# A decoder step on one core: VectorE's list in the feed-forward loop takes the weight remainder ahead of the gate product

## The chip, the core and the metric

The kernel runs on one core of a Trainium2 chip. Five engines with lists of their own work side by side: TensorE (PE) multiplies, VectorE (DVE) and ScalarE (ACT) do the elementwise work, GpSimd (POOL) a little of it, SyncE (SP) issues most of the loads. Each engine executes its list in order, and semaphores are all that ties the lists together. The metric is device time in microseconds (us), lower is better.

## The reference

One inference step of a two-layer decoder. 288 columns run through it together: 256 positions of a prompt and 8 samples of 4 positions. Each layer is a mixer (attention, a gated recurrence and a short convolution behind one input projection), a cross attention and a gated feed-forward block. What the change touches is the feed-forward block:

```python
def conv_ffn(x, g, w_up_l, cw, w_down_l, prev):
    u = rmsnorm(x, g) @ w_up_l                 # 1024 -> 2 x 2816
    u, new = causal_dwconv(u, prev, cw)        # width 3, along the positions
    a, b = jnp.split(u, 2, axis=-1)
    return (jax.nn.silu(a) * b) @ w_down_l, new
```

Everything is in float32.

## The kernel before

Columns of the activations lie along the free axis, channels on the 128 partitions. A product in float32 is made of three products in a rounded format (fp32r): every operand is split into a rounded part ("hi") and the remainder ("lo" = operand minus hi), and PE adds hi x hi, hi x lo and lo x hi (lines 1206, 1207, 1208). ACT makes each hi by a copy into the rounded type, DVE makes each lo by a subtraction. So no weight can be multiplied before both engines have been over it.

The up projection of a layer is cut into 22 chunks (FT). Chunk i holds 128 channels of the half `a` and 128 of the half `b`; its weights are 128 partitions x 2048 elements, loaded into one of four slots of a ring (SP waits until PE is done with the chunk four loads earlier). For each chunk:

- ACT, step `round` (line 1092): hi of the weights, two chunks ahead of PE. DVE, step `rest` (line 1624): their remainder, written over the loaded weights. PE waits for it (`w_lo`) before a chunk's first product.
- PE, step `up` for a = 0, 1: 24 matmuls each, 48 a chunk. DVE takes each result out of PSUM (lines 1897, 1898), ACT scales a copy for the convolution's first tap (line 1136) and keeps the last columns (line 1138).
- DVE, step `convolve`: the other two taps for both halves (line 1906, four instructions, with a drain behind each pair). ACT then makes the silu of half a (line 1150).
- DVE, step `gate` (lines 1915 and 1916): silu times half b, which is the tile hT[i] of the down projection's input; its second instruction signals `h_tile`. ACT, same step (line 1154): hi of that tile, signals `h_hi`. DVE, step `h_rest` (line 1629): its remainder, signals `h_lo`.

The down projection makes two output tiles at a time, from weights in three parts: tiles 0 to 7, 8 to 15 and 16 to 21 of hT. Before each part PE waits for the part's weights and for the `h_lo` of its tiles.

The order of all this is written out by hand in `layer_schedule`: one list of steps, from which each engine takes those it has a part in. There is no scheduler behind it. In turn i of the loop the list says `h_rest` of i-2, `round` of chunk i+2, `up` of i (a), `convolve` of i-1, `up` of i (b), `pads` of i+1 (ACT only, line 1145), and then `gate` of i-1 and `rest` of chunk i+2. On ACT the turn ends with the copy of line 1154, and the next turn begins with the `round` of the chunk after. Names in the rows: `ring` is the weight ring, `ring_r` its remainder, `keysT_r` and `vals_r` hold the rounded weights, `mix_r`, `XG_r` and `rawk_r` the split activations, and `phase` holds every activation buffer of the stage, with hT in it (`phase_r`: its hi and lo).

Of the kernel before, what the change touches and what calls it, by code (L numbers as in the profile page):

```python
# [139 lines left out]
def layer_schedule(l):  # L140
# [5 lines left out]
    def a(who, step, *args):  # L146
        s.append((step, args, who))
# [193 lines left out]
    for i in range(FT):  # L341
        if i >= 2:
            a("op", "h_rest", i - 2)
        ahead = ("up", i + 2) if i + 2 < FT else ("down", i + 2 - FT)
        if i:
            a("op", "round", *ahead, l)
        a("D", "up", i, 0)
        if i:
            a("op", "convolve", i - 1)
        a("D", "up", i, 1)  # L350
        if i + 1 < FT:
            a("op", "pads", i + 1)
        if i:
            a("op", "gate", i - 1)
            a("op", "rest", *ahead, l)
        if i == 0:
            a("D", "ssq", 2)
    a("op", "h_rest", FT - 2)
# [42 lines left out]
class Banks:  # L401


    def __init__(self):
        self.steps = [(-1, *x) for x in PROLOGUE]
        for l in range(DEPTH):
            self.steps += [(l, *x) for x in layer_schedule(l)]
        self.steps += [(DEPTH, *x) for x in EPILOGUE]
        self.emptying_steps = emptied_order(self.steps)
        fills = [x for x in self.steps if x[3] != "op"]  # L410
        self.of = {x[:3]: n for n, x in enumerate(fills)}
        emptied = {}
        for who, steps in (("A", self.steps), ("D", self.emptying_steps)):
            own = [x for x in steps if x[3] == who]
            emptied.update({x[:3]: (who, n + 1) for n, x in enumerate(own)})
        self.before = [emptied[x[:3]] for x in fills]
# [1528 lines left out]
```

## Time and profile before

| | |
|---|---|
| median of 3 runs | 958.0 us (955.32 to 958.16) |
| the profiled execution | 956.8 us, of which the span is 955.1 us |
| mean granted TensorE clock | 0.955 |
| PE busy over the span | 915.8 us (96%) |
| DVE busy over the span | 639.5 us (67%) |
| ACT busy over the span | 455.0 us (48%) |
| up projection, first layer | about 273 to 414 us of the span |
| up projection, second layer | about 732 to 873 us |

The span runs from the first to the last instruction of the program. Shares of busy time are means over stages that differ; the up projection is read by itself, from a window of its own, below. A start in a timeline row is in us from the span's start, and the number in brackets at its end is how long the engine had been idle, with what ended the wait.

### The profile page before, as it was taken

The numbers are of one execution on the slowest core, as the hardware profiler recorded it, in microseconds if no ns is written. First come the engines' busy times: TensorE is split into PE (matmuls) and PEld (weight loads), VectorE is DVE, ScalarE is ACT, GpSimd is POOL, SyncE is SP. The second block draws the span as 40 slices with busy tenths as digits, with TensorE's granted clock in tenths as the row PEclk, the third lists the DMA queues.
The fourth block names the chain that finished last, engine by engine and source line by source line (L and its number), as shares of the span: only waits on it lengthen the run. The fifth ranks groups of instructions, "written<-read, shape, count | busy, mean of one in ns | idle before, by whom it ended". The sixth has DMA issues, their size and how long they took to land.

```text
span 955.1 us, 17339 instructions
## 1 busy us (share of the span) xinstructions
PE 915.8 (96%) x6566; PEld 861.7 (90%) x6566; DVE 639.5 (67%) x1296; ACT 455.0 (48%) x896; POOL 133.1 (14%) x237
## 2 busy tenths in 40 slices
PE   5889999998999999999989999999899999999996
PEld 4889988996789999999989989899768999999996
DVE  4567863673378999974455786456436899998543
ACT  4452541434457666653444254234344766665332
POOL 1412310242000000000241231005210000000001
PEclk9989998899689999999999999989978999999999
DMA  8654631196236556555556554108641665565432
GB/s 256 185 133 142 179 90 46 56 255 183 63 89 174 153 160 176 175 161 175 152 142 165 167 169 124 45 18 224 182 134 51 170 173 153 160 177 162 157 123 67
DMA packets 209405, 137.68 MB, mean 144 GB/s; under 512 B 23475, under 2 KB 202203, under 8 KB 209323
## 3 DMA queue, kind: packets, MB, share of 16 engines
q1 hardware_dynamic: 199904, 111.11, 41.3%
q0 software_dynamic: 8288, 22.85, 8.3%
q10 hardware_dynamic: 1131, 2.62, 0.8%
q8 instruction: 53, 0.87, 0.4%
q14 instruction: 29, 0.24, 0.1%
HBM read 131.11 MB, written 5.44 MB: 143 GB/s over the span
## 4 chain that ended last, share of the span: by engine, by line
PE 91%; DVE 3%; DMA 2%; ACT 2%; issue 1%; ACTq 0%; DVEq 0%; SPq 0%
PE banks L1206 21%; PE banks L1207 21%; PE banks L1208 21%; PE banks L1384 3%; PE banks L1466 2%; PE banks L1474 2%; PE banks L1349 2%; PE banks L1306 2%; PE banks L1201 2%; PE banks L1434 2%; PE banks L1300 1%; PE banks L1362 1%; DMA ring<-in_w_in 1%; PE banks L1316 1%; PE banks L1415 1%
## 5 line engine op out<-in xcount | busy, mean ns | idle before, releaser
L1208 PE MATMUL banks<-mix_r,ring_r 128*128 128x288 f32 x1008 | 300.2, 298 | 0.0
L1208 PEld LDWEIGHTS banks<-mix_r,ring_r 128*128 128x128 f32 x1008 | 193.5, 192 | 0.0
L1206 PE MATMUL banks<-mix_r,ring_r 128*128 128x288 f32 x480 | 151.1, 315 | 9.8 <-ACT keysT L921 3.7
L1207 PE MATMUL banks<-XG_r,keysT_r 128*128 128x288 f32 x384 | 113.3, 295 | 0.0
L1092 ACT CAST ring_r<-ring 128x1024 fp32r<-128x1024 f32 x60 | 62.4, 1046 | 101.8 <-DMA ring<-in_w_in 76.1
L1206 PEld LDWEIGHTS banks<-mix_r,ring_r 128*128 128x128 f32 x480 | 93.8, 196 | 16.5 <-issue 9.2
L1207 PE MATMUL banks<-XG_r,ring_r 128*128 128x288 f32 x352 | 107.2, 305 | 0.0
L1624 DVE TENSOR_TENSOR ring_r<-ring,keysT_r 128x2048 fp32r<-128x2048 f32 (+1 forms) x36 | 80.2, 2228 | 37.2 <-ACT keysT_r L1092 37.2
L1208 PE MATMUL banks<-phase_r,ring_r 128*128 128x288 f32 x352 | 103.4, 294 | 0.0
L1207 PE MATMUL banks<-XG_r,vals_r 128*128 128x288 f32 x320 | 94.4, 295 | 0.0
L1906 DVE SCALAR_TENSOR_TENSOR phase<-phase,fpar 128x304 f32<-128x304 f32 x176 | 86.1, 531 | 3.9 <-ACT phase L1136 0.6
L1206 PE MATMUL banks<-mix_r,keysT_r 128*128 128x288 f32 x288 | 86.0, 299 | 0.0
L1624 DVE TENSOR_TENSOR ring_r<-ring,vals_r 128x2048 fp32r<-128x2048 f32 (+1 forms) x32 | 71.0, 2220 | 18.8 <-ACT vals_r L1092 18.8
L1624 DVE TENSOR_TENSOR ring_r<-ring,ring_r 128x1024 fp32r<-128x1024 f32 x60 | 74.9, 1249 | 12.7 <-ACT ring_r L1092 12.3
L1092 ACT CAST keysT_r<-ring 128x2048 fp32r<-128x2048 f32 (+1 forms) x36 | 66.7, 1859 | 25.1 <-DMA ring<-in_w_down 25.0
L1136 ACT ACTIVATE phase<-phase,fpar 128x304 f32<-128x304 f32 x88 | 48.4, 551 | 58.7 <-DVE phase L1898 58.7
L1207 PEld LDWEIGHTS banks<-XG_r,keysT_r 128*128 128x128 f32 x384 | 72.1, 188 | 0.2
L1206 PE MATMUL banks<-mix_r,vals_r 128*128 128x288 f32 x240 | 71.0, 296 | 0.0
L1207 PEld LDWEIGHTS banks<-XG_r,ring_r 128*128 128x128 f32 x352 | 69.6, 198 | 0.2
L1092 ACT CAST vals_r<-ring 128x2048 fp32r<-128x2048 f32 (+1 forms) x32 | 59.3, 1854 | 19.5 <-DMA ring<-in_w_down 19.5
L1208 PEld LDWEIGHTS banks<-phase_r,ring_r 128*128 128x128 f32 x352 | 66.6, 189 | 0.0
L1207 PEld LDWEIGHTS banks<-XG_r,vals_r 128*128 128x128 f32 x320 | 60.1, 188 | 0.0
(301 smaller groups left out, 2015.0 us busy)
## 6 DMA issues: line engine op xcount, KB each, us to landing
ring<-in_w_up SPq DMA_DIRECT2D x88, 512.0 KB, 5.2
ring<-in_w_in SPq DMA_DIRECT2D x36, 512.0 KB, 4.3
ring<-in_w_down SPq DMA_DIRECT2D x16, 1024.0 KB, 5.2
ring<-in_w_down SPq DMA_DIRECT2D x8, 768.0 KB, 4.8
rawk<-in_cache_k POOLq DMA_DIRECT2D x32, 128.0 KB, 2.8
vals<-in_cache_v POOLq DMA_DIRECT2D x32, 128.0 KB, 2.5
ring<-in_w_in SPq DMA_DIRECT2D x16, 256.0 KB, 4.1
rawk<-in_cache_mem_k POOLq DMA_DIRECT2D x16, 256.0 KB, 4.7
```

The lines of the kernel that those rows point to most:

```text
L1092: nc.scalar.copy(hi_part[:, 0:tiles * width], both[:, 0:tiles * width]).then_inc(w_hi, 1)
L1136: ac(yab[i % 2][ab][:, 0:304], uab[i % 2][ab][:, 0:304], ACT.Identity, scale=fpar[:, 3 * l, c:c + 1]).then_inc(s["u_c0"], 1)
L1201: last = mm(out_[:, 0:N], w[:, k, cols], xg(l, stage, k), start=k == 0, stop=k == KT_D - 1)
L1206: mm(out_, hi_w, hi_x, start=start, stop=False)
L1207: mm(out_, hi_w, lo_x, start=False, stop=False)
L1208: return mm(out_, lo_w, hi_x, start=False, stop=stop)
L1306: last = mm(o[:, P * c:P * c + P], mg[:, k, P * t:P * t + P], w[:, k], start=k == 0, stop=k == KT_D - 1)
L1349: last = mm(o[:, 0:256], qs[:, P * b:P * b + P], keysT[:, p, b], start=b == 0, stop=b == 7)
L1384: last = mm(o[0:n, at:at + n // 2], hk[r, p, c], q, start=True, stop=True)
L1434: last = mm(o[64 * p:64 * p + 64, 0:256], qs[:, 576 * p + 64 * b:576 * p + 64 * b + 64], keysT[:, p, b], start=b == 0, stop=b == 7)
L1624: v.tensor_tensor(lo[:, cols], both[:, cols], hi_part[:, cols].bitcast(F32), ALU.subtract).then_inc(w_lo, 1)
L1906: last = v.scalar_tensor_tensor(out=y[ab][:, 0:304], in0=uab[i % 2][ab][:, w:304 + w], scalar=fpar[:, 3 * l + w, c:c + 1], in1=y[ab][:, 0: ...
```

## The change

Two lines of the hand-written order change places: in turns 1 to 21 of the loop the step `rest` of the chunk two on stands ahead of the step `gate` of the chunk before. `gate` has a part on DVE and on ACT, `rest` has one on DVE alone, so only DVE's list differs; the lists of PE, ACT, POOL and SP are the same, instruction by instruction. Nothing is added or taken away.

```diff
         if i + 1 < FT:
             a("op", "pads", i + 1)
         if i:
+            a("op", "rest", *ahead, l)
             a("op", "gate", i - 1)
-            a("op", "rest", *ahead, l)
         if i == 0:
             a("D", "ssq", 2)
     a("op", "h_rest", FT - 2)
```

DVE's list in the first layer, from the second `up` of a turn to the second `up` of the next, before (line 1915 and 1916 are `gate`, 1624 is `rest`, 1629 is `h_rest` of the tile that this same `gate` has made, 1897 and 1898 are `up`, 1906 is `convolve`; the words in brackets are the semaphores that an instruction waits for):

```order
L1915 TENSOR_TENSOR phase<-phase 128x256 [waits u_silu]
L1916 TENSOR_TENSOR phase<-phase 128x32
L1624 TENSOR_TENSOR ring_r<-ring,keysT_r 128x2048 [waits w_hi]
L1629 TENSOR_TENSOR phase_r<-phase,phase_r 128x288 [waits h_hi]
L1897 TENSOR_TENSOR phase<-banks,Rn 128x256 [waits u_last,u_c0,filled]
```

and the same place now:

```order
L1624 TENSOR_TENSOR ring_r<-ring,keysT_r 128x2048 [waits w_hi]
L1915 TENSOR_TENSOR phase<-phase 128x256 [waits u_silu]
L1916 TENSOR_TENSOR phase<-phase 128x32
L1629 TENSOR_TENSOR phase_r<-phase,phase_r 128x288 [waits h_hi]
L1897 TENSOR_TENSOR phase<-banks,Rn 128x256 [waits u_last,u_c0,filled]
```

The 2048-wide subtraction stood between `gate` and `h_rest`; now nothing does.

DVE's list where the loop ends, now (the last turn, then the steps written behind the loop, which were not moved):

```order
L1624 TENSOR_TENSOR ring_r<-ring,vals_r 128x2048 [waits w_hi]
L1915 TENSOR_TENSOR phase<-phase 128x256 [waits u_silu]
L1916 TENSOR_TENSOR phase<-phase 128x32
L1629 TENSOR_TENSOR phase_r<-phase,phase_r 128x288 [waits h_hi]
L1906 SCALAR_TENSOR_TENSOR phase<-phase,fpar 128x304 [waits u_c0]
L1906 SCALAR_TENSOR_TENSOR phase<-phase,fpar 128x304 x3
L1915 TENSOR_TENSOR phase<-phase 128x256 [waits u_silu]
L1916 TENSOR_TENSOR phase<-phase 128x32
L1624 TENSOR_TENSOR ring_r<-ring,keysT_r 128x1536 [waits w_hi]
L1629 TENSOR_TENSOR phase_r<-phase,phase_r 128x288 [waits h_hi]
```

The first four rows have changed as above; the last `gate`, the remainder of the third part of the down weights and the last `h_rest` stand as they did.

ACT's list, before and now (1154 is the hi copy of the tile, 1092 the rounding of the next weights, 1136 the first tap of the next chunk):

```order
L1145 COPY phase<-ust 128x8x2 [waits u_conv]
L1145 COPY phase<-ust 128x8x2
L1154 CAST phase_r<-phase 128x288 [waits h_tile]
L1092 CAST keysT_r<-ring 128x2048 [waits loaded1]
L1136 ACTIVATE phase<-phase,fpar 128x304 [waits h_tile,emptied_by_dve]
```

No instruction of ACT has moved; what it waits for comes from DVE at another place of DVE's list.

## Rows read from the trace of the kernel before

**Rows 1.** The page: busy times of the engines, and the chain that ended last.
```profile
PE 915.8 (96%) x6566; PEld 861.7 (90%) x6566; DVE 639.5 (67%) x1296; ACT 455.0 (48%) x896; POOL 133.1 (14%) x237
...
PE 91%; DVE 3%; DMA 2%; ACT 2%; issue 1%; ACTq 0%; DVEq 0%; SPq 0%
```

**Rows 2.** Window of the first up projection: length, busy per engine (instructions), clock, DMA.
```profile
290.00:414.00 124.00, 124.00 (x932) 124.00 (x931) 115.34 (x236) 81.22 (x176) 0.00 (x0) 1.00 0.57 163
```

**Rows 3.** Timeline of DVE, chunk 5, one turn: start, duration, line, operation, idle before.
```profile
313.47 0.42 DVE L1897 TENSOR_TENSOR phase<-banks,Rn 128x256 f32<-128x256 f32 x1 [0.19 <-issue]
...
313.91 0.42 DVE L1915 TENSOR_TENSOR phase<-phase 128x256 f32<-128x256 f32 x1
314.24 0.19 DVE L1916 TENSOR_TENSOR phase<-phase 128x32 f32<-128x32 f32 x1
314.35 2.29 DVE L1624 TENSOR_TENSOR ring_r<-ring,vals_r 128x2048 fp32r<-128x2048 f32 x1
316.55 0.45 DVE L1629 TENSOR_TENSOR phase_r<-phase,phase_r 128x288 fp32r<-128x288 f32 x1
316.92 0.42 DVE L1897 TENSOR_TENSOR phase<-banks,Rn 128x256 f32<-128x256 f32 x1
...
317.35 2.03 DVE L1906 SCALAR_TENSOR_TENSOR phase<-phase,fpar 128x304 f32<-128x304 f32 x4
319.57 0.42 DVE L1897 TENSOR_TENSOR phase<-banks,Rn 128x256 f32<-128x256 f32 x1 [0.19 <-issue]
```

**Rows 4.** Timeline of DVE: second `up` of chunks 3, 17 and 18.
```profile
301.28 0.42 DVE L1897 TENSOR_TENSOR phase<-banks,Rn 128x256 f32<-128x256 f32 x1 [0.54 <-issue]
...
388.94 0.42 DVE L1897 TENSOR_TENSOR phase<-banks,Rn 128x256 f32<-128x256 f32 x1 [0.49 <-PE banks L1208]
...
395.34 0.42 DVE L1897 TENSOR_TENSOR phase<-banks,Rn 128x256 f32<-128x256 f32 x1 [0.49 <-PE banks L1208]
```

**Rows 5.** Timeline of ACT, chunk 3: the tile's hi copy and the rounding behind it.
```profile
302.60 0.43 ACT L1154 CAST phase_r<-phase 128x288 fp32r<-128x288 f32 x1
...
302.93 1.91 ACT L1092 CAST vals_r<-ring 128x2048 fp32r<-128x2048 f32 x1
```

**Rows 6.** Timeline where DVE's list ends the first layer's loop: DVE, then ACT.
```profile
414.54 0.42 DVE L1897 TENSOR_TENSOR phase<-banks,Rn 128x256 f32<-128x256 f32 x1 [0.49 <-PE banks L1208]
...
420.46 0.18 DVE L1916 TENSOR_TENSOR phase<-phase 128x32 f32<-128x32 f32 x1
...
424.20 0.45 DVE L1629 TENSOR_TENSOR phase_r<-phase,phase_r 128x288 fp32r<-128x288 f32 x1
...
420.68 0.43 ACT L1154 CAST phase_r<-phase 128x288 fp32r<-128x288 f32 x1 [0.61 <-DVE phase L1916]
```

**Rows 7.** Timeline of the first turns: DVE, ACT, and DVE in the second layer.
```profile
287.07 0.42 DVE L1897 TENSOR_TENSOR phase<-banks,Rn 128x256 f32<-128x256 f32 x1
...
289.15 0.43 DVE L1915 TENSOR_TENSOR phase<-phase 128x256 f32<-128x256 f32 x1 [1.56 <-ACT phase L1150]
...
291.80 0.45 DVE L1629 TENSOR_TENSOR phase_r<-phase,phase_r 128x288 fp32r<-128x288 f32 x1
...
284.91 1.90 ACT L1092 CAST vals_r<-ring 128x2048 fp32r<-128x2048 f32 x1
...
288.66 0.46 ACT L1150 ACTIVATE phase<-phase 128x304 f32<-128x304 f32 x1
...
753.33 0.42 DVE L1897 TENSOR_TENSOR phase<-banks,Rn 128x256 f32<-128x256 f32 x1 [0.19 <-issue]
```

**Rows 8.** Last matmul of the first down pair in either layer; DVE's last `h_rest`.
```profile
431.65 0.29 PE L1208 MATMUL banks<-phase_r,ring_r 128*128 128x288 f32 x1
...
890.14 0.29 PE L1208 MATMUL banks<-phase_r,ring_r 128*128 128x288 f32 x1
...
882.73 0.45 DVE L1629 TENSOR_TENSOR phase_r<-phase,phase_r 128x288 fp32r<-128x288 f32 x1
```

**Rows 9.** The page: loads of the up weights, count, KB each, us to landing.
```profile
ring<-in_w_up SPq DMA_DIRECT2D x88, 512.0 KB, 5.2
```

## The prediction

> **What bounds the kernel now.** I read the page first: PE is busy 96% of the span and 91% of the chain that ended last is PE, while DVE is busy 67% [rows 1]. By that page alone DVE has a third of its time to spare. But the share is a mean over stages, and the change is in one. So the second view is the window of the first up projection: in 124 us PE is busy for all 124.00, at a granted clock of 1.00 (its level of 2.4 GHz), and DVE for 115.34, which is 93% [rows 2]. The third view is DVE's timeline, for two beats. Late in the stage the second `up` of a chunk starts every 6.40 us (388.94, 395.34) and has waited for PE each time [rows 4]: PE's beat, 48 matmuls of 0.133 us. Earlier, the same place comes round after 319.57 - 313.47 = 6.10 us with no wait for PE [rows 3]: that is what DVE itself needs for a chunk, since it enters the stage late and is catching up. The reader is to see that PE bounds the stage, and that DVE's room is 6.40 - 6.10 = 0.30 us a chunk and no more.
>
> **What the change moves.** Nothing is added or removed, no load is moved, and the lists of PE, ACT, POOL and SP are the same. On DVE 21 remainders a layer, 42 in all, come ahead of 42 gate products.
>
> What is gained: the remainder of a chunk is ready one gate product earlier, 314.35 - 313.91 = 0.44 us [rows 3]. PE has had it about 3 us before its need: in the beat of 6.40 us the remainder for two chunks on ends 389.81 + 2.28 - 388.94 = 3.15 us behind the second `up`, and PE wants it about 6.1 us behind it. So that gain is worth nothing on the path.
>
> What is lost is a cover. `h_rest` needs ACT's hi copy of the tile, and that needs the second instruction of `gate`. Before, the 2.20 us of the remainder stood between them, and ACT's copy was done under it: for the gate of 302.05 ACT copied at 302.60 to 303.03 [rows 5], and `h_rest` came at 304.35 without a wait. Now `h_rest` stands right behind `gate`, so DVE has to wait for a round trip through ACT each time. Its price from rows: the second gate instruction ends 0.18 to 0.19 us after its start; ACT starts 0.04 us later (420.46 + 0.18 = 420.64, start 420.68), copies for 0.43 us [rows 6]; and the way back is 0.03 to 0.04 us (the silu ends at 288.66 + 0.46 = 289.12, the gate that waits for it starts at 289.15) [rows 7]. Without the wait the next instruction starts 0.10 us behind the second gate instruction (314.35 against 314.24) [rows 3]. So 0.18 + 0.04 + 0.43 + 0.04 - 0.10 = 0.59 us a chunk. ACT is free to take the copy at once: what stands ahead of it in its list has been done during the remainder. As bounds: if nothing but ACT's copy counted it would be 0.33 us (0.43 - 0.10), and if ACT's other small copies (0.31 us in its timeline) were still ahead it would be 0.90 us. I take 0.59, as each piece of it is a row for the same pair of engines.
>
> [...]
>
> So DVE's own beat becomes 6.10 + 0.59 = 6.69 us against PE's 6.40, and DVE falls back by 0.29 us a chunk. Now what that lag runs into, in the first layer.
>
> - Start. The first gate waits 1.56 us for ACT's first silu (ended 289.12) [rows 7]. The moved remainder fills that hole: its weights were rounded by 284.91 + 1.90 = 286.81, so it starts at 287.07 + 0.44 = 287.51, the gate at 289.71, and `h_rest` follows 0.34 + 0.69 = 1.03 us later at 290.74, against 291.80. That is 1.06 us gained, once a layer: the second `up` of chunk 2 moves from 294.82 (313.47 less three beats of 6.10 and the one pause below) to 293.76.
> - Pauses. At 301.28 DVE stands 0.54 us instead of 0.19 with nothing to wait for [rows 4]; the same 0.35 us shows in the PE-bound stretch as one beat of 6.45, then 6.35, eight chunks apart. I count three in each layer. Before they went into the room; now they count, 1.05 us a layer.
> - Loop. From chunk 2 to chunk 21 it is 19 beats: the second `up` of chunk 21 is at 293.76 + 19 x 6.69 + 1.05 = 421.92, against 414.54 [rows 6].
> - End. From there to the end of the last `h_rest` it took 424.20 + 0.45 - 414.54 = 10.11 us; one more round trip stands in it, so 10.70 us. The last `h_lo` is at 432.62 and PE can go on at 432.66.
> - PE. The third part of the first down pair, 36 matmuls, needs that `h_lo`. Its last matmul starts at 431.65 [rows 8], so the part begins at 431.65 - 35 x 0.133 = 427.0. PE comes 5.66 us late.
>
> On the way PE waits for weights first. Their lead is now some 2.9 + 0.4 us, less DVE's lag, which is 0.8 us at chunk 2 (293.76 against 414.54 - 19 x 6.40 = 292.94); with 0.29 a chunk and two pauses it is used up at about chunk 12; from there each chunk costs PE 0.3 us more, some 4.1 us by the second part of the down weights, and the last 1.6 us come at the third part, on `h_rest`. Behind that part the lead is there again: the next weights are loaded and rounded on PE's progress, so the rest of the layer is shifted, not stretched. Where this needs other work to be in time I looked for it: ACT's rounding of 1.91 us [rows 5] now starts behind the later copy and has 3.9 us until DVE wants it; a load lands in 5.2 us [rows 9] and is issued when PE has left the slot, which is earlier against DVE than before.
>
> The second layer repeats it: the third part begins at 890.14 - 4.65 = 885.49 [rows 8]; chunk 2 at 753.33 less the same kind of start (1.08 us) is 752.25 [rows 7]; 752.25 + 127.11 + 1.05 + 10.70 + 0.04 = 891.15, again 5.66 late. (The end stretch is the same 10.11 us: its `h_rest` ends at 882.73 + 0.45 = 883.18 [rows 8].)
>
> Sum: 2 x 5.66 = 11.3 us. The profiled execution took 956.8 us (span 955.1 and 1.7 around it), so 968.1 us. The median of the runs, 958.0 us, lies 1.2 above that execution and would give 969.3; I write 968.
>
> **Rivals.**
> 1. The wait costs less, or DVE's room is larger, than I take. The shift of a layer is 19 x (beat - 6.39): 6.39 is the beat at which 293.76 + 19 beats + 1.05 + 10.74 comes to 427.0. With the 8.66 us in which DVE is not busy in the window [rows 2] spread over its 19.4 chunks, the room is 0.45 us, the beat 6.40 + 0.59 - 0.45 = 6.54 us, and the time 956.8 + 2 x 2.8 = 962.4. For it: busy time is what the window measures. Against it: the 6.10 of [rows 3] is a beat without any wait for PE, and holds 0.19 us of idle time that does not go away. The Trainium skill, Perfetto Trace Analysis, section "Identifying the Most-Contended Engine", takes occupancy as a fair measure for Vector; by that rule this rival would be the forecast, and the 6.10 us of the trace disagree with it.
> 2. Not slower: the lag never reaches PE. The mechanism is DVE's lead: 2.3 us at the third down part (427.0 against 424.65), about 3 us at each chunk's weights, and the 1.06 us won at the start. It decides at a beat of 6.39 us, a wait of 0.29 us or less. Then PE starts no matmul later than before, and the time is 956.8 us. For it: PE has never waited in the stage. Against it: ACT's copy alone takes 0.43 us. That the change has no effect at all would end here too, but the two lists differ at 42 places.
> 3. Slower by more: the stops take PE's clock to its lower level, 1.2 GHz. If that held for the third down part of both layers, 36 matmuls of 0.133 us each would take twice as long: 2 x 4.8 us, 977.7 us. Against it: stops of 0.3 us a chunk are short, and the clock in the window is 1.00.
> 4. Faster: the 1.06 us of the first turns reach PE in both layers, 954.7 us. Nothing speaks for it, since PE does not wait for DVE there.
>
> **Numbers.** Forecast 0.74, its own range 965 to 972 (the pauses hidden in the new wait would take off 2.1, a way of 0.1 us more each time would add some 4). Rival 1 0.11, rival 2 0.09, rival 3 0.04, rival 4 0.02. The range goes down to 961, so that most of rival 1 is in, and up to 973; rivals 2 to 4 stay outside. A wait of 0.33 or 0.90 us, the outer bounds, would give about 958 and 981 (beats of 6.43 and 7.00 us, by the formula of rival 1). A measurement of this kernel tells 0.3%, some 2.9 us, from no change: slower by more 0.88 (forecast, rivals 1 and 3), within 0.10 (rival 2 and a part of rival 4), faster 0.02.
>
> **What would show it.** DVE's timeline has, ahead of 21 `h_rest` of a layer, an idle time of about 0.5 us ended by ACT's line 1154; the second `up` comes every 6.69 us and has stopped waiting for PE; the first gate no longer waits 1.56 us. PE shows waits ended by DVE's line 1624 from about chunk 12 on, of about 0.3 us, and one of about 1.6 us ended by line 1629, in each layer; the window from 290 us on is no longer full for PE. I am wrong if DVE still waits for PE at line 1897 late in the stage, if the idle time ahead of line 1629 is well under 0.3 us, or if PE's stops are ended by anything but these two lines.

## The result, and the profile after

| | before | after |
|---|---|---|
| median of 4 runs | 957.2 us (955.3 to 958.2) | 968.3 us (965.9 to 970.0) |
| ratio | | 1.0116 (1.0087 to 1.0146) |
| the profiled execution, its span | 956.8, 955.1 us | 970.0, 968.3 us |

The change made the kernel 1.2% slower, 11.1 us on the medians. The profiled execution of after is the slowest of its four; what it has over the 11.1 us lies outside the stage, as the last table of this section shows.

First the page of after: the span, and the chain of work that ended last, by engine and by line.

```profile
span 968.3 us, 17339 instructions
...
PE 73%; DVE 16%; ACT 4%; DVEq 3%; issue 2%; DMA 1%; ACTq 0%; SPq 0%
PE banks L1206 15%; PE banks L1207 15%; PE banks L1208 15%; DVE ring_r L1624 7%; DVE phase L1906 4%; PE banks L1384 3%; DVEq L1910 3%; PE banks L1466 2%; PE banks L1474 2%; PE banks L1349 2%; PE banks L1306 2%; PE banks L1201 2%; PE banks L1434 2%; PE banks L1300 1%; PE banks L1362 1%
```

In [rows 1] the chain was 91% PE and 3% DVE. Now DVE has 16% of it, led by the weight remainder (line 1624), and the drains of the convolution (line 1910, DVE's queue) stand in it by name. Busy shares do not tell it: DVE is busy 66% of this span, against 67%.

The same window as [rows 2], columns as there:

```profile
290.00:414.00 124.00, 122.76 (x906) 120.76 (x905) 109.09 (x219) 76.20 (x169) 0.00 (x0) 1.00 0.58 162
```

PE does 906 matmuls in it where it did 932, at the same granted clock of 1.00 (2.4 GHz). Its busy time is down by 1.2 us only: a matmul is drawn 0.29 us long and one starts every 0.133 us, so that most of a short stop is covered by the drawing. And DVE, which now bounds the stage, is less busy than before.

One early turn of DVE in the timeline of after (start, duration, line, idle before), to be held against [rows 3]:

```profile
309.74 0.42 DVE L1897 TENSOR_TENSOR phase<-banks,Rn 128x256 f32<-128x256 f32 x1 [0.19 <-issue]
...
310.18 2.28 DVE L1624 TENSOR_TENSOR ring_r<-ring,vals_r 128x2048 fp32r<-128x2048 f32 x1
312.38 0.42 DVE L1915 TENSOR_TENSOR phase<-phase 128x256 f32<-128x256 f32 x1
312.71 0.18 DVE L1916 TENSOR_TENSOR phase<-phase 128x32 f32<-128x32 f32 x1
313.39 0.46 DVE L1629 TENSOR_TENSOR phase_r<-phase,phase_r 128x288 fp32r<-128x288 f32 x1 [0.50 <-ACT phase_r L1154]
...
316.42 0.42 DVE L1897 TENSOR_TENSOR phase<-banks,Rn 128x256 f32<-128x256 f32 x1 [0.19 <-issue]
```

and ACT at the same time:

```profile
312.93 0.43 ACT L1154 CAST phase_r<-phase 128x288 fp32r<-128x288 f32 x1 [1.77 <-DVE phase L1916]
313.27 1.91 ACT L1092 CAST vals_r<-ring 128x2048 fp32r<-128x2048 f32 x1
```

The round trip is there piece by piece: the gate's second instruction ends at 312.89, ACT starts at 312.93 (it had been idle for 1.77 us), ends at 313.36, and DVE goes on at 313.39. From 312.71 to 313.39 it is 0.68 us where 0.10 would do, 0.58 lost. The turn takes 316.42 - 309.74 = 6.68 us. The round trip is the same in every turn; grouped by line, over the whole program:

```profile
L1629 DVE TENSOR_TENSOR phase_r<-phase,phase_r x44: 451/459/461, 293.0 to 898.0; 128x288 fp32r<-128x288 f32 x44
its engine sat idle before it (us, times) until:
  ACT phase_r L1154: 21.0, 42
who waited for it (us, times):
  PE banks L1206: 2.9, 2
```

That is 42 waits of 0.50 us. Late in the loop, at chunks 16 and 17, DVE keeps this beat (6.69 us) and does not wait for PE as it did in [rows 4]:

```profile
390.34 0.42 DVE L1897 TENSOR_TENSOR phase<-banks,Rn 128x256 f32<-128x256 f32 x1 [0.19 <-issue]
...
397.03 0.42 DVE L1897 TENSOR_TENSOR phase<-banks,Rn 128x256 f32<-128x256 f32 x1 [0.19 <-issue]
```

Twice PE itself waits for line 1629. That is the third part of the first down pair, in PE's timeline:

```profile
433.24 0.29 PE L1208 MATMUL banks<-phase_r,ring_r 128*128 128x288 f32 x1
434.96 0.37 PE L1206 MATMUL banks<-phase_r,keysT_r 128*128 128x288 f32 x1 [1.44 <-DVE phase_r L1629]
```

PE starts nothing for 434.96 - 433.24 = 1.72 us, 1.6 more than a matmul's spacing. The shorter stops at the chunks have to be read from starts as well:

```profile
372.75 0.29 PE L1208 MATMUL banks<-rawk_r,ring_r 128*128 128x288 f32 x1
373.10 0.37 PE L1206 MATMUL banks<-mix_r,vals_r 128*128 128x288 f32 x1
373.30 0.29 PE L1207 MATMUL banks<-XG_r,vals_r 128*128 128x288 f32 x1
```

The remainder of this chunk ended at 372.99; the chunk begins at 373.10, 0.35 us behind its forerunner, and its second matmul follows after 0.20 us: 0.28 us more than two spacings of 0.133. No idle time is named, since the matmul before is drawn to 373.04. Stops of this kind stand at every chunk from chunk 12 on (the first behind the matmul of 352.45), and at no chunk before it.

Where the time went, by three marks in either profile: the second `up` of chunk 1 (line 1897), the last matmul of the first down pair (line 1208), the end of the span.

| | before | after | shift |
|---|---|---|---|
| first layer, chunk 1 [rows 7] | 287.07 | 289.31 | 2.24 |
| first layer, first down pair [rows 8] | 431.65 | 439.67 | 8.02 |
| second layer, chunk 1 | 745.56 | 752.97 | 7.41 |
| second layer, first down pair [rows 8] | 890.14 | 903.31 | 13.17 |
| end of the span | 955.1 | 968.3 | 13.2 |

The two stages have 5.78 and 5.76 us, 11.5 in all. The 2.24 us ahead of the first stage and the 0.6 us given back between the stages are differences of single executions: the lists are the same there, and in the seven experiments the first of these marks lies anywhere from 286.99 to 290.38 us.

### The profile page after: what moved, and what is told of

It is laid out like the page before. It is cut to its first block, busy times and chain, and to the rows that moved or that the text cites. A ratio compares the mean times of both kernels' runs of the same rounds, so it can differ in the third digit from the quotient of the medians.

```text
span 968.3 us, 17339 instructions
## 1 busy us (share of the span) xinstructions
PE 925.1 (96%) x6566; PEld 866.3 (89%) x6566; DVE 640.7 (66%) x1296; ACT 455.1 (47%) x896; POOL 135.4 (14%) x237
## 4 chain that ended last, share of the span: by engine, by line
PE 73%; DVE 16%; ACT 4%; DVEq 3%; issue 2%; DMA 1%; ACTq 0%; SPq 0%
PE banks L1206 15%; PE banks L1207 15%; PE banks L1208 15%; DVE ring_r L1624 7%; DVE phase L1906 4%; PE banks L1384 3%; DVEq L1910 3%; PE banks L1466 2%; PE banks L1474 2%; PE banks L1349 2%; PE banks L1306 2%; PE banks L1201 2%; PE banks L1434 2%; PE banks L1300 1%; PE banks L1362 1%
## 5 line engine op out<-in xcount | busy, mean ns | idle before, releaser
L1208 PEld LDWEIGHTS banks<-mix_r,ring_r 128*128 128x128 f32 x1008 | 195.4, 194 | 0.0
L1206 PEld LDWEIGHTS banks<-mix_r,ring_r 128*128 128x128 f32 x480 | 96.0, 200 | 16.7 <-issue 12.7
L1624 DVE TENSOR_TENSOR ring_r<-ring,vals_r 128x2048 fp32r<-128x2048 f32 (+1 forms) x32 | 71.0, 2218 | 11.3 <-ACT vals_r L1092 11.3
```

Of the source, the lines that this page charges most:

```text
L1206: mm(out_, hi_w, hi_x, start=start, stop=False)
L1208: return mm(out_, lo_w, hi_x, start=False, stop=stop)
L1624: v.tensor_tensor(lo[:, cols], both[:, cols], hi_part[:, cols].bitcast(F32), ALU.subtract).then_inc(w_lo, 1)
```

## The experiments

Theory T is that of the prediction: DVE waits for a round trip through ACT, its beat rises above PE's, and its lag eats its lead over PE. Rival R1: not DVE's wait but ACT's later copy is the price, since the rounding of the next weights stands behind that copy. Rival R2: the remainder itself is slower in its new place. All times are compared with the kernel before, run beside them on the same chip (median 957.0 us for the first four, 956.7 us for the last three).

**1. Cover put back in another way.** `h_rest` moves behind `convolve`; the weight remainder stays ahead of the gate, and ACT's copy and rounding stay as late as in the changed kernel. ACT's step `up` has to name the copy that it was ordered behind through DVE.

```diff
     for i in range(FT):
-        if i >= 2:
-            a("op", "h_rest", i - 2)
 ...
         if i:
             a("op", "convolve", i - 1)
+        if i >= 2:
+            a("op", "h_rest", i - 2)
 ...
-    act.wait_ge(s["h_tile"], FT * l + i - 1)
+    act.wait_ge(s["h_tile"], FT * l + i - 1); act.wait_ge(s["h_hi"], FT * l + i - 1)
```

> The changed kernel, but the remainder of the tile (h_rest) stands behind convolve instead of right behind gate, so that 2.7 us of VectorE work lie between gate and h_rest again. ScalarE's hi copy of the tile and its rounding of the next weights stay as late as in the changed kernel. Theory T (VectorE waits for a round trip through ScalarE and loses its room): no wait ahead of line 1629, VectorE's own beat back at 6.10 us, about 957 us, as before. Rival R1 (the price is that ScalarE's copy, and behind it the rounding of the weights, come 2.2 us later, so that PE gets its weights late): still about 968 us, with PE waiting at a chunk's first product. Rival R2 (the remainder of the weights is itself slower where it now stands): still above 960 us, with line 1624 above 2.29 us.

956.9 us, ratio to before 0.9999 (0.9985 to 1.0013): the whole loss is gone. Its timeline of DVE:

```profile
351.18 2.28 DVE L1624 TENSOR_TENSOR ring_r<-ring,keysT_r 128x2048 fp32r<-128x2048 f32 x1
353.38 0.42 DVE L1915 TENSOR_TENSOR phase<-phase 128x256 f32<-128x256 f32 x1
353.71 0.18 DVE L1916 TENSOR_TENSOR phase<-phase 128x32 f32<-128x32 f32 x1
353.94 0.42 DVE L1897 TENSOR_TENSOR phase<-banks,Rn 128x256 f32<-128x256 f32 x1
...
354.38 2.03 DVE L1906 SCALAR_TENSOR_TENSOR phase<-phase,fpar 128x304 f32<-128x304 f32 x4
356.50 0.46 DVE L1629 TENSOR_TENSOR phase_r<-phase,phase_r 128x288 fp32r<-128x288 f32 x1
```

The remainder stands where the change put it and takes 2.28 us as ever, so R2 falls. ACT's copy cannot start before 353.9 either, so R1 falls too: the late rounding costs nothing. Between the end of the gate (353.89) and `h_rest` (356.50) there are 2.6 us, filled with other work, and no wait. (One `h_rest` of each layer, behind the loop, still stands right behind its gate; its wait of 0.50 us is all that is left of the 42. DVE's own beat, where it was catching up, was 6.01 us, not 6.10: `h_rest` also fills half of the 0.19 us behind the convolution's drain. PE bounds the stage, so nothing comes of it, and no version faster than the kernel before is in sight here.)

**2. The suspected wait made longer.** ACT copies each tile into an unused buffer ahead of the copy that signals.

```diff
-    nc.scalar.copy(hT_hi[:, i], hT[:, i]).then_inc(s["h_hi"], 1)
+    nc.scalar.copy(sqr[:], hT[:, i]); nc.scalar.copy(hT_hi[:, i], hT[:, i]).then_inc(s["h_hi"], 1)
```

> The changed kernel with ScalarE's hi copy preceded by a second copy of the same tile into an unused buffer, some 0.34 us more ahead of the signal. T: the wait ahead of line 1629 grows from 0.50 to about 0.84 us, VectorE's beat from 6.69 to 7.03 us, a layer's shift from 5.7 to 19 x (7.03 - 6.39) + 0.3 = 12.5 us, so about 957 + 25 = 982 us. R1: ScalarE's rounding comes another 0.34 us later, but against two chunks of lead; no more than 1 or 2 us above the changed kernel, about 969 us. R2: no difference, 968 us.

983.6 us, ratio 1.0281 (1.0250 to 1.0312), 26.9 us above before (23.9 to 29.9). DVE in its timeline:

```profile
339.43 0.18 DVE L1916 TENSOR_TENSOR phase<-phase 128x32 f32<-128x32 f32 x1
340.45 0.46 DVE L1629 TENSOR_TENSOR phase_r<-phase,phase_r 128x288 fp32r<-128x288 f32 x1 [0.83 <-ACT phase_r L1154]
```

The wait is 0.83 us and the turn 7.02 us, as worked out. 0.33 us more a turn on ACT, which is idle for more than a third of the window, has cost some 16 us on top of the change.

**3. The same second copy in the old order.** The edit of 2, made to the kernel before.

> The kernel before with the same second copy on ScalarE. T: ScalarE's two copies (0.8 us) still lie under the 2.20 us of the remainder, no wait ahead of line 1629, the same time as before, about 957 us. R1: the rounding of the weights is 0.34 us later in each chunk; if that is what costs, some us slower, about 960 us.

956.7 us, ratio 0.9995 (0.9980 to 1.0010); no `h_rest` waits. The same ACT work costs some 16 us or nothing, by whether DVE has something to do in the meantime. That speaks against R1 a second time.

**4. The wait kept, room made for it.** One of the convolution's four instructions, the middle tap of half b, is left out.

```diff
-                        for ab in (0, 1):
+                        for ab in (0, 1)[:w]:
```

> The changed kernel without one of the four tap instructions of convolve (the middle tap of half b is left out in both layers), which takes some 0.5 us a chunk off VectorE. The round trip is still waited for. T: what counts is the beat against 6.39 us; it becomes 6.69 - 0.5 = 6.19 us, so VectorE still waits some 0.5 us ahead of line 1629 in each chunk, yet PE never waits, and the time is that of before, about 957 us. A theory in which each wait is paid on the path (42 x 0.5 us) would still show about 968 us.

956.6 us, ratio 1.0002 (0.9983 to 1.0021). DVE in its timeline:

```profile
380.66 0.46 DVE L1629 TENSOR_TENSOR phase_r<-phase,phase_r 128x288 fp32r<-128x288 f32 x1 [0.50 <-ACT phase_r L1154]
...
381.47 1.58 DVE L1906 SCALAR_TENSOR_TENSOR phase<-phase,fpar 128x304 f32<-128x304 f32 x3
383.41 0.42 DVE L1897 TENSOR_TENSOR phase<-banks,Rn 128x256 f32<-128x256 f32 x1 [0.35 <-PE banks L1208]
```

All 42 waits of 0.50 us are still there, 21.0 us in sum, and none is paid: DVE waits for PE again at line 1897. So it is not the wait by itself that costs, it is the beat above PE's.

**5 and 6. The change in one half of the loop.** In turns 1 to 11 only, and in turns 12 to 21 only; the edit shown is the first, the other has `i >= 12`.

```diff
-            a("op", "rest", *ahead, l)
-            a("op", "gate", i - 1)
+            a("op", *(("rest", *ahead, l) if i <= 11 else ("gate", i - 1)))
+            a("op", *(("gate", i - 1) if i <= 11 else ("rest", *ahead, l)))
```

> The change in turns 1 to 11 of each layer only, the old order from turn 12 on. T, by a hand calculation with beats of 6.69 and 6.10 us against PE's 6.40: VectorE's lag uses up its lead at chunk 12 or so, PE waits some 1.7 us there, and then VectorE catches up; what PE has lost is not won back, so 1.7 us a layer, about 957 + 3.4 = 960.5 us. If only the lag at the end counted, there would be no loss: 957 us. If each wait were paid, 22 x 0.5: 968 us less a half, about 962.5 us.

First half: 958.8 us, ratio 1.0027 (1.0011 to 1.0042), 2.6 us above before (1.1 to 4.0). The interval holds the 3.4 us expected, and the 5.5 us of "each wait is paid" is outside it, as is no loss at all. In the trace PE's starts lose 1.5 us in the first layer and 1.2 us in the second. Those are the stops ahead of chunks 12 to 14; this is the last, in the first layer:

```profile
364.51 0.29 PE L1208 MATMUL banks<-rawk_r,ring_r 128*128 128x288 f32 x1
365.31 0.37 PE L1206 MATMUL banks<-mix_r,vals_r 128*128 128x288 f32 x1 [0.50 <-issue]
```

Behind it there are none, and DVE, back at turns of 6.10 us, catches up without giving PE back what it lost. The second layer loses about 0.35 us less, which is the length of one pause of DVE: one of them falls into turns 1 to 11 there, and two in the first layer. The expectation had 1.7 us for both.

> The change in turns 12 to 21 of each layer only. T: the lag begins at nothing and comes to some 3 us by the end, less than the lead of the weights, so PE waits at no chunk; but the last h_rest comes 1.4 us later than PE wants it at the third part of the first down pair, so about 957 + 2.8 = 960 us, with one stop of PE in each layer, ended by line 1629. If each wait were paid: about 962.5 us. If only waits for weights counted: 957 us.

Second half: 959.4 us, ratio 1.0028 (1.0009 to 1.0047), 2.7 us above before (0.9 to 4.5), against 2.8 expected. One stop of PE in each layer, at the third part of the first down pair, in the first layer:

```profile
430.20 0.29 PE L1208 MATMUL banks<-phase_r,ring_r 128*128 128x288 f32 x1
431.63 0.37 PE L1206 MATMUL banks<-phase_r,keysT_r 128*128 128x288 f32 x1 [1.14 <-DVE phase_r L1629]
```

The two halves together cost 5.3 us, less than half of the 11.1 of the whole: each half has the lead to itself, and the whole has to share one.

**7. The first turn alone.** The same edit with `i == 1`.

> The change in turn 1 of each layer only. T: the moved remainder fills VectorE's wait for the first silu (1.56 us), VectorE is 1.06 us earlier from chunk 2 on and meets PE's beat some chunks sooner; PE does not wait for VectorE there, so no difference, about 957 us. The rival that the early start reaches PE: about 955 us, a little faster.

955.9 us, ratio 0.9999 (0.9985 to 1.0012): no difference. DVE does reach PE's beat at chunk 6 where it took until chunk 10 before; PE does not notice.

## Why the prediction was right

Forecast: 968.0 us; measured: 968.3. Step by step:

- **PE bounds the stage, DVE's room is 0.30 us a chunk.** Held. In experiment 4 DVE's beat is about 6.2 us (it waits for PE 0.16 us of each 6.40, the 0.35 less the 0.19 behind the drain), and that is free; 6.68 us is not.
- **The wait of 0.59 us.** Measured 0.58 from the starts, all of it in the four pieces that the prediction listed. The wait is listed as 0.50 us only: without a wait an instruction of DVE starts 0.08 us ahead of the recorded end of the one before (the remainder at 314.35, the second gate instruction recorded to 314.24 + 0.19 = 314.43 [rows 3]), and this overlap is lost as well.
- **The first turn's gain.** Held: no `gate` waits for the first silu any more. From the second `up` of chunk 1 to `h_rest` it took 291.80 - 287.07 = 4.73 us [rows 7] and takes 292.97 - 289.31 = 3.66, so 1.07 us won, 1.06 forecast.

```profile
289.31 0.42 DVE L1897 TENSOR_TENSOR phase<-banks,Rn 128x256 f32<-128x256 f32 x1
...
291.95 0.42 DVE L1915 TENSOR_TENSOR phase<-phase 128x256 f32<-128x256 f32 x1
...
292.97 0.46 DVE L1629 TENSOR_TENSOR phase_r<-phase,phase_r 128x288 fp32r<-128x288 f32 x1 [0.50 <-ACT phase_r L1154]
```

- **Three pauses of 0.35 us a layer.** Held: the second `up` comes about 7.04 us after the one before in turns 3, 11 and 19 of the first layer, and as often in the second. They are in the sum of 11.3 us with 2.1; without them the same sum gives 9.2.
- **PE stops from chunk 12, then 1.6 us at the third part.** Held in place and size: in the first layer the stops ahead of the third part add up to 4.0 us in PE's starts, against 4.1. The prediction was off in how it would show: it promised waits ended by line 1624, and the view of waits lists one of them in the first layer, with 0.2 us:

```profile
PE banks L1206 <- DVE phase_r L1629: 1.4, 1, 1.4
PE banks L1206 <- issue: 0.8, 2, 0.4
PE banks L1206 <- DVE ring_r L1624: 0.2, 1, 0.2
```

The two put down to "issue" would be a sign of being wrong by the prediction's own words, but they are ended by line 1624 too. They stand at chunks 13 and 21, whose remainders DVE made right behind a pause. For chunk 13:

```profile
357.34 2.28 DVE L1624 TENSOR_TENSOR ring_r<-ring,keysT_r 128x2048 fp32r<-128x2048 f32 x1
...
359.72 0.38 PE L1206 MATMUL banks<-mix_r,keysT_r 128*128 128x288 f32 x1 [0.41 <-issue]
```

The remainder ends at 359.62 and PE starts at 359.72, 0.10 us behind it, as at the other chunks (above: 372.99 and 373.10).

The chain of waits names it better. This is one turn of after, in order of time:

```profile
370.80 2.20 DVE ring_r L1624
372.99 0.34 DVE phase L1915
373.33 0.11 DVE phase L1916
373.45 0.02 issue
373.47 0.44 ACT phase_r L1154
...
377.49 2.20 DVE ring_r L1624
```

PE is not in this turn: the end of the kernel is reached through DVE and ACT's copy. The view follows them back to 343.17 us, the second `up` of chunk 9, and there steps over to PE, because the end of a half chunk on PE falls into DVE's idle 0.19 us. DVE did not wait for that: the half that it takes there was multiplied by 339.79 us, and its turns on either side are 6.69 us.
- **Nothing behind the stage takes it up.** Held: from the last matmul of the second layer's first down pair to the end of the span it is 65.0 us in both profiles.
- **The rivals.** A larger room (962.4 us, by the occupancy of the window) falls: with it the change would have cost 5.6 us, and it cost 11.1 (8.3 to 14.0). DVE's idle 0.19 us behind the drain of each turn is time that occupancy counts as room, and in this order of the list it is not (in experiment 1 `h_rest` fills half of it). The lag that never reaches PE is what experiments 1 and 4 show, at beats below 6.39 us. The lower clock falls: the granted clock is 1.00 in the window of after, and also from 415 to 440 us and from 885 to 905 us, where the stops at the third parts lie.

The 5.78 and 5.76 us of the stages stand against 5.66. The term that was a little small is the way from the last `h_rest` to PE:

```profile
434.37 0.45 DVE L1629 TENSOR_TENSOR phase_r<-phase,phase_r 128x288 fp32r<-128x288 f32 x1
```

It ends at 434.82, and PE starts at 434.96: 0.14 us, where the prediction took 0.04. From there to the last matmul of the part (439.67) it takes 4.71 us instead of 35 x 0.133 = 4.66. DVE's own part of the sum, from the second `up` of chunk 1 to the end of the last `h_rest`, was forecast as 432.62 - 287.07 = 145.55 us and measures 434.82 - 289.31 = 145.51.

## What to carry to other kernels

Ask of an engine at two thirds of its time what its beat is in the stage that matters, and what the bound engine's is: here 6.10 against 6.40 us, and everything that lengthens a turn by more than the difference is paid, once the lead built up elsewhere is used up. A long operation that stands between a producer and a consumer on the same engine may be the cover of a round trip through another engine; before moving it, look what then stands next to what. A loss that depends on a lead does not add up: half the change cost a quarter of the whole.

## What was not expected of the hardware

DVE's pauses: 0.35 us every eight turns, at turns 3, 11 and 19 of the first layer and 5, 13 and 21 of the second, in before, after and experiments 2, 3 and 5 to 7, with nothing that DVE waits for. They go by the place in DVE's list, not by the time: counted in the trace from 0, with the drains and semaphore instructions, which makes 16 records a turn, the six stand at records 575, 703, 831, 1471, 1599 and 1727 of DVE, each a multiple of 128 from the next. Experiment 4 has 15 records a turn, so the same numbers fall on other instructions; in the two stages only record 703 shows there, with 0.43 us between two taps of the convolution:

```profile
356.82 0.98 DVE L1906 SCALAR_TENSOR_TENSOR phase<-phase,fpar 128x304 f32<-128x304 f32 x2 [0.43 <-issue]
```

In experiment 1, where the same records stand behind `h_rest` and not behind the drain, no turn shows a pause. They cost nothing while DVE has room, and by the sum above they are a fifth of this loss (2.1 of 11.1 us); no run at a beat above PE's is without them. What they are is not shown.
